# Planning the gathered rows first: a reordered routing stage between attention and experts

**Profile.** How to read it: one execution, slowest core, us unless ns; L and a number is a source line. 1 busy time by engine, 2 the same in 40 slices (tenths; PEclk the granted TensorE clock), 3 DMA queues, 4 the chain that set the end, 5 groups by cost and what they waited for, 6 DMA issues and landing times.

```text
span 982.0 us, 12954 instructions
## 1 busy us (share of the span) xinstructions
PE 894.2 (91%) x4491; PEld 612.6 (62%) x4491; DVE 476.7 (49%) x1162; ACT 359.5 (37%) x840; POOL 202.3 (21%) x305
## 2 busy tenths in 40 slices
PE   6999999999999999999988999989998777778998
PEld 5877878788787666645556678763332322223786
DVE  3364373736557489937887645641111112115562
ACT  3643342434343378853346533201111112114321
POOL 1233040504030134475610010010111011100100
PEclk9999999999999999999999999999999999999999
DMA  7335233332222331101401358799999999994511
GB/s 213 118 89 160 81 117 86 108 91 65 86 65 65 109 97 46 31 2 65 161 27 39 92 184 329 266 344 349 418 418 419 418 418 417 417 416 177 193 44 53
DMA packets 80085, 179.09 MB, mean 182 GB/s; under 512 B 16850, under 2 KB 32260, under 8 KB 80020
## 3 DMA queue, kind: packets, MB, share of 16 engines
q1 hardware_dynamic: 71556, 160.27, 45.1%
q0 software_dynamic: 7424, 17.98, 4.9%
q10 hardware_dynamic: 1040, 0.00, 0.1%
HBM read 163.92 MB, written 21.64 MB: 189 GB/s over the span
## 4 chain that ended last, share of the span: by engine, by line
PE 34%; DMA 15%; DVE 5%; issue 1%; ACT 1%; SPq 0%; DVEq 0%; ACTq 0%; POOLq 0%
DMA raw_e<-in_w_ei 12%; PE acc L676 6%; PE acc L804 5%; PE acc L1394 4%; PE acc L1431 4%; PE acc L692 3%; PE acc L1543 2%; DMA raw_e<-in_w_eo 2%; PE tp L1377 2%; PE acc L774 1%; PE acc L1504 1%; PE tp L1527 1%; PE tp L665 1%; DMA xg<-hn_rows,src_row 1%; PE acc L1606 1%
## 5 line engine op out<-in xcount | busy, mean ns | idle before, releaser
L1394 PE MATMUL acc<-whi,lhi 128*128 128x512 f32 (+2 forms) x432 | 169.9, 393 | 5.3 <-DVE wlo L1858 5.2
L1394 PE MATMUL acc<-wlo,lhi 128*128 128x512 f32 (+2 forms) x432 | 166.8, 386 | 0.0
L1394 PE MATMUL acc<-whi,llo 128*128 128x512 f32 (+2 forms) x432 | 166.8, 386 | 0.0
L676 PE MATMUL acc<-raw_e,xT 128*64 128x512 f32 x500 | 119.0, 605 | 28.7 <-DMA raw_e<-in_w_ei 27.3
L1649 ACT ACTIVATE whi<-raw,gcol 128x512 fp32r<-128x512 f32 (+2 forms) x96 | 61.5, 689 | 121.8 <-issue 115.2
L676 PEld LDWEIGHTS acc<-raw_e,xT 128*64 128x64 f32 x500 | 36.8, 138 | 106.6 <-issue 104.8
L1394 PEld LDWEIGHTS acc<-whi,lhi 128*128 128x128 f32 x432 | 82.2, 190 | 23.9 <-DVE wlo L1858 7.9
L1394 PEld LDWEIGHTS acc<-whi,llo 128*128 128x128 f32 x432 | 82.1, 190 | 16.7
L1394 PEld LDWEIGHTS acc<-wlo,lhi 128*128 128x128 f32 x432 | 82.1, 190 | 15.5
L1858 DVE SCALAR_TENSOR_TENSOR wlo<-raw,gcol,whi 128x512 fp32r<-128x512 f32 (+2 forms) x96 | 64.8, 716 | 48.0 <-ACT whi L1649 48.0
L1082 DVE TENSOR_TENSOR gg<-acc,gg 128x256 f32<-128x256 f32 x16 | 6.8, 425 | 133.3 <-ACT gg L827 133.3
(11 more groups left out here) (267 smaller groups left out, 1495.1 us busy)
## 6 DMA issues: line engine op xcount, KB each, us to landing
raw_e<-in_w_ei SPq DMA_DIRECT2D x125, 512.0 KB, 15.9
raw_e<-in_w_eo SPq DMA_DIRECT2D x64, 512.0 KB, 16.4
raw<-in_w_in SPq DMA_DIRECT2D x40, 512.0 KB, 3.6
raw<-in_w_out SPq DMA_DIRECT2D x8, 512.0 KB, 5.5
wp_raw<-in_w_ple_gate SPq DMA_DIRECT2D x8, 512.0 KB, 12.4
raw_e<-y_rows SPq DMA_DIRECT2D x4, 1024.0 KB, 8.3
va_rows<-raw POOLq DMA_DIRECT2D x12, 256.0 KB, 3.1
vh<-va_rows SPq DMA_DIRECT2D x8, 384.0 KB, 3.5
```

What stands on the lines that cost most here:

```text
L676: mm = pe.matmul(acc[rows, 0, :], xT[:, 2 * c + k, rows], tile_in(slots[2 * c + b])[:, 512 * k:512 * k + 512], start=(c == 0 and k == 0), ...
L1394: mm = pe.matmul(bank, x, W[w], start=(kk == 0 and x is hi and w == 0), stop=(kk == c.kt - 1 and x is lo))
```

**Starting point.**

| what | value |
|---|---|
| time, median of 3 runs | 985.11 us (982.26 to 986.87) |
| the profiled execution: its own time | 982.0 us, first to last instruction (the span of the page); the timed runs are other executions |
| busy: PE, DVE, ACT, POOL | 91%, 49%, 37%, 21% |
| DMA read and written, mean over the span | 189 GB/s |
| data moved in the slices from about 687 to 884 us | 416 to 419 GB/s |
| data moved from 634 to 654 us, 654 to 664, 664 to 674 | 388 and 416, 236, 293 GB/s |
| first filler of the routing stage (18 products on TensorE) | 638.60 to 646.62 us |
| rows planned: last `memset` before `routed` | ends at 651.04 us |
| first gather issued on POOL; xg landed on the chain | 652.06 us; 659.05 us |

**Computes.**

```python
def _hier_moe(x, w_rg, b_rg, w_re, b_re, w_ei, w_eo):
    n = x.shape[0]
    p_grp = jax.nn.softmax((x @ w_rg) + b_rg, axis=-1)
    p_top, g_sel = lax.top_k(p_grp, 1)                       # one of 4 groups
    le = ((x @ w_re) + b_re).reshape(n, N_GROUPS, EXP_PER_GROUP)
    le = jnp.take_along_axis(le, g_sel[:, :, None], axis=1)[:, 0]
    v_top, i_top = lax.top_k(le, TOP_K_IN_GROUP)             # two of its 8 experts
    w_top = jax.nn.softmax(v_top, axis=-1) * p_top
    e_id = g_sel * EXP_PER_GROUP + i_top
    gate = jnp.sum(jax.nn.one_hot(e_id, N_EXPERTS) * w_top[..., None], axis=1)
    y = jnp.zeros_like(x)
    for e in range(N_EXPERTS):                               # 32 experts, 1024 -> 2*256 -> 1024
        a, b = jnp.split(x @ w_ei[e], 2, axis=-1)
        y = y + gate[:, e:e + 1] * ((jax.nn.silu(a) * b) @ w_eo[e])
    return y
```

**Patch.** The plan is split. VectorE first makes only what the row numbers to gather need; the softmax weights, the destination rows, the gates, the block table and `n_blocks` follow. TensorE makes two products of ten steps (25 and 50 columns) where it made one (75 columns), and `routed` now counts two events: the first releases gather 0, the second the rest of the stage, TensorE's expert loop included. Small operations are merged or dropped (the start of an expert's extra blocks is one scan; empty slots come from an offset in `token`). The tables `in_block` and `ge` move: `in_block` from the gather buffer `xg` to `rt`. The row norm of the last tile goes behind its routing. The second filler grows from 16 to 24 products. The last store of `hn_rows` goes behind four loads of `w_ple_gate`, and the weight tile 27, the loads of `p` and gather 1 wait for gather 0 to land.

```diff
+    ROUTE_FILL = 24
+    EMPTY = 4.0 * NASSIGN
...
-            store_rows(TILES - 1)
             for k in range(3, 7):
                 gate_weights(k)
+            store_rows(TILES - 1)
             gate_weights(7)
...
-            sp.wait_ge(routed, 1)
+            sp.wait_ge(routed, 2)
+            sp.wait_ge(ld_xg[0], 16)
             fixed_tile(sp, PRELOADED - 1)
...
-                mm = pe.matmul(acc[:, 0, 0:3 * PAIRS], R["in_block"][:, n, :], R["what"][:, n, :], start=(n == 0),
+                mm = pe.matmul(acc[:, 0, 0:PAIRS], R["in_block"][:, n, :], R["what"][:, n, 0:PAIRS], start=(n == 0),
                                stop=(n == 2 * TILES - 1))
             mm.then_inc(plan_done, 1)
-            keep_busy(16, 1)
-            pe.wait_ge(routed, 1)
+            pe.wait_ge(plan_in, 3)
+            for n in range(2 * TILES):
+                mm = pe.matmul(acc[:, 2, 0:2 * PAIRS], R["in_block"][:, n, :], R["what"][:, n, PAIRS:3 * PAIRS],
+                               start=(n == 0), stop=(n == 2 * TILES - 1))
+            mm.then_inc(plan_done, 1)
+            keep_busy(ROUTE_FILL, 1)
+            pe.wait_ge(routed, 2)
...
-        R["in_block"] = big[:, 0:2 * TILES * P].rearrange("p (a b) -> p a b", b=P)
-        R["ge"] = big[:, 2 * TILES * P:2 * TILES * (P + PAIRS + 1)].rearrange("p (a b) -> p a b", b=PAIRS + 1)
+        R["in_block"] = rt[:, 2560:2560 + 2 * TILES * P].rearrange("p (a b) -> p a b", b=P)
+        R["ge"] = big[:, D:D + 2 * TILES * (PAIRS + 1)].rearrange("p (a b) -> p a b", b=PAIRS + 1)
...
+            link(dve.tensor_tensor_scan(R["startof"], R["step"], cnt[:, 0:NE], float(NE), ALU.add, ALU.add))
+            link(dve.scalar_tensor_tensor(R["later"], ranks[:, 0:TILES, :], float(SLOTS),
+                                          R["startof"].unsqueeze(1).broadcast_to([P, TILES, NE]), ALU.is_ge, ALU.mult))
...
+                dve.tensor_tensor(R["what"][:, part_, 0:PAIRS], R["oh_blk"][:, part_, :],
+                                  token[:, :, 0:1].broadcast_to([P, TILES, PAIRS]), ALU.mult).then_inc(plan_in, 1)
             dve.wait_ge(grp_exp, 1)
...
+            dve.wait_ge(plan_done, 1)
+            dve.tensor_scalar(src_row[:, 0:PAIRS], acc[:, 0, 0:PAIRS], EMPTY, None, ALU.add).then_inc(routed, 1)
+
+            dve.wait_ge(plan_in, 2)
             for j in range(2):
...
                 dve.scalar_tensor_tensor(what[:, :, PAIRS:2 * PAIRS], ohb, float(REAL * j), what[:, :, 0:PAIRS],
                                          ALU.mult, ALU.add)
-                dve.tensor_tensor(what[:, :, 2 * PAIRS:3 * PAIRS], ohb,
-                                  R["w"][:, j, :].unsqueeze(2).broadcast_to([P, TILES, PAIRS]),
-                                  ALU.mult).then_inc(plan_in, 1)
+                ins = dve.tensor_tensor(what[:, :, 2 * PAIRS:3 * PAIRS], ohb,
+                                        R["w"][:, j, :].unsqueeze(2).broadcast_to([P, TILES, PAIRS]), ALU.mult)
+            ins.then_inc(plan_in, 1)
...
+            dve.wait_ge(plan_done, 2)
+            link(dve.tensor_scalar(dst_row[:, 0:PAIRS], acc[:, 2, 0:PAIRS], EMPTY, None, ALU.add))
+            link(dve.tensor_copy(gate_of[:, 0:PAIRS], acc[:, 2, PAIRS:2 * PAIRS]))
             dve.sem_inc(routed, 1)
...
             gather(0)
+            pool.wait_ge(ld_xg[0], 16)
+            pool.wait_ge(routed, 2)
             gather(1)
...
                 if idx:
                     logits(idx - 1)
-                normal_rows(idx)
+                if idx < TILES - 1:
+                    normal_rows(idx)
             logits(TILES - 1)
+            normal_rows(TILES - 1)
             late_vector(dve, link)
```

More of the change, by code:

```diff
@@ L201, in trunk @@
         routing = ExitStack()
-        rt = sb("rt", [P, 3584], c=routing)
+        rt = sb("rt", [P, 3840], c=routing)
         routing.close()
@@ L815, in late_scalar @@
             act.activation(R["e2"], R["d2"], ACT.Exp).then_inc(exp2_out, 1)
-            act.wait_ge(routed, 1)
+            act.wait_ge(routed, 2)
             def tokens(i):
@@ L935, in trunk @@
                             ("idx", (2, TILES)), ("w", (2, TILES)), ("hot1", (2, TILES, NE)), ("hot", (TILES + 1, NE)), ("more", (NE, MORE)),
-                            ("cnt", (NE,)), ("cum", (NE,)), ("startof", (NE,)), ("later", (TILES, NE)), ("slot", (2 * TILES,)),
+                            ("cnt", (NE + 1,)), ("cum", (NE,)), ("startof", (NE,)), ("step", (NE,)), ("later", (TILES, NE)), ("slot", (2 * TILES,)),
                             ("nge", (2 * TILES,))):
@@ L959, in trunk @@
         at += (NBLK - NE) * NE
-        assert at <= 3584, at
+        assert at <= 2560, at
         def route_tile(dve, link, t, last):
@@ L992, in late_vector @@
                                               iota[:, 192:192 + NE])
+            dve.wait_ge(rank_done, 1)
+            ranks = acc[:, 5, 0:(TILES + 1) * NE].rearrange("p (t e) -> p t e", e=NE)
+            cnt = R["cnt"]
+            link(dve.tensor_tensor(R["more"], ranks[:, TILES, :].unsqueeze(2).broadcast_to([P, NE, MORE]),
+                                   io_slots[:, 1:].unsqueeze(1).broadcast_to([P, NE, MORE]), ALU.is_gt))
+            link(dve.tensor_reduce(cnt[:, 1:NE + 1], R["more"], AX.X, ALU.add))
@@ new lines, in late_vector @@
+            link(dve.tensor_tensor_scan(R["startof"], R["step"], cnt[:, 0:NE], float(NE), ALU.add, ALU.add))
+            link(dve.scalar_tensor_tensor(R["later"], ranks[:, 0:TILES, :], float(SLOTS),
+                                          R["startof"].unsqueeze(1).broadcast_to([P, TILES, NE]), ALU.is_ge, ALU.mult))
+            link(dve.tensor_tensor(R["later"], R["later"], io_e.unsqueeze(1).broadcast_to([P, TILES, NE]), ALU.add))
+            link(dve.scalar_tensor_tensor(R["slotbase"], R["later"], float(SLOTS), ranks[:, 0:TILES, :], ALU.mult,
+                                          ALU.add))
@@ new lines, in late_vector @@
+            for j in range(2):
+                ins = dve.tensor_tensor(R["hot1"][:, j, :, :], R["hot1"][:, j, :, :], R["slotbase"], ALU.mult)
+            link(ins)
+            link(dve.tensor_reduce(R["slot"], R["hot1"].rearrange("p j t e -> p (j t) e"), AX.X, ALU.add))
+            both = R["slot"].rearrange("p (j t) -> p j t", j=2)
+            link(dve.tensor_tensor(both, both, token[:, :, 2].unsqueeze(1).broadcast_to([P, 2, TILES]), ALU.add))
+            n2 = 2 * TILES
+            link(dve.tensor_tensor(R["ge"], io_pair.unsqueeze(1).broadcast_to([P, n2, PAIRS + 1]),
+                                   R["slot"].unsqueeze(2).broadcast_to([P, n2, PAIRS + 1]), ALU.is_le))
@@ new lines, in late_vector @@
+            dve.tensor_tensor(R["oh_blk"], R["ge"][:, :, 0:PAIRS], R["ge"][:, :, 1:PAIRS + 1], ALU.subtract)
+            link(dve.tensor_reduce(R["nge"], R["ge"][:, :, 1:PAIRS + 1], AX.X, ALU.add))
+            link(dve.scalar_tensor_tensor(R["slot"], R["nge"], -float(P), R["slot"], ALU.mult, ALU.add))
+            for j in range(2):
+                part_ = slice(j * TILES, j * TILES + TILES)
+                dve.tensor_tensor(R["in_block"][:, part_, :], R["slot"][:, part_].unsqueeze(2).broadcast_to([P, TILES, P]),
+                                  io128.unsqueeze(1).broadcast_to([P, TILES, P]), ALU.is_equal)
+                dve.tensor_tensor(R["what"][:, part_, 0:PAIRS], R["oh_blk"][:, part_, :],
+                                  token[:, :, 0:1].broadcast_to([P, TILES, PAIRS]), ALU.mult).then_inc(plan_in, 1)
@@ L999, in late_vector @@
             link(dve.tensor_tensor(R["w"][:, 0, :], R["d2"], R["gsum"], ALU.mult))
[L1000 to L1037, removed]
+            link(dve.tensor_tensor(R["w"][:, 1, :], R["w"][:, 0, :], R["e2"], ALU.mult))
+            dve.wait_ge(plan_done, 1)
@@ L1038, in late_vector @@
+            dve.tensor_scalar(src_row[:, 0:PAIRS], acc[:, 0, 0:PAIRS], EMPTY, None, ALU.add).then_inc(routed, 1)
+            dve.wait_ge(plan_in, 2)
             for j in range(2):
                 part_ = slice(j * TILES, j * TILES + TILES)
-                dve.tensor_tensor(R["in_block"][:, part_, :], R["slot"][:, part_].unsqueeze(2).broadcast_to([P, TILES, P]),
-                                  io128.unsqueeze(1).broadcast_to([P, TILES, P]), ALU.is_equal)
                 ohb, what = R["oh_blk"][:, part_, :], R["what"][:, part_, :]
-                tok = token[:, :, 0:1].broadcast_to([P, TILES, PAIRS])
@@ L1044, in late_vector @@
-                link(dve.tensor_tensor(what[:, :, 0:PAIRS], ohb, tok, ALU.mult))
                 dve.scalar_tensor_tensor(what[:, :, PAIRS:2 * PAIRS], ohb, float(REAL * j), what[:, :, 0:PAIRS],
                                          ALU.mult, ALU.add)
-                dve.tensor_tensor(what[:, :, 2 * PAIRS:3 * PAIRS], ohb,
-                                  R["w"][:, j, :].unsqueeze(2).broadcast_to([P, TILES, PAIRS]),
-                                  ALU.mult).then_inc(plan_in, 1)
+                ins = dve.tensor_tensor(what[:, :, 2 * PAIRS:3 * PAIRS], ohb,
```

(18 more changed lines are left out.)

**Forecast.** The expert weight stream, released by the first pair's start, was taken to set the end; +3.9 us for later transposes and -1.9 us for a faster first pair gave +2 to +2.5 us: 987.3 us, range 982.5 to 991.0.

**After the run.** Slower: a run takes 0.67% more time than it did.

The change takes 993.23 us (median of 8 runs, 987.3 to 997.65) against 985.6 us: ratio 1.0067, 95% interval 1.0045 to 1.0089. It is slower by two thirds of a per cent (all ratios here are the recorded ones; they are not quotients of the medians, which would be 1.0077). Run again beside the kernel before on another occasion, the ratio was 1.0067 again (1.0042 to 1.0092).

The account below looks back on a forecast made before the run.

Parts of the forecast that it names:

- The first term: On TensorE, second product and 24 fillers make transposes start near 663.1 instead of 659.19 us: +3.9 us.
- The second term: On TensorE, the 2.77 us gap vanishes, and the first pair takes 6.87 instead of 8.78 us: -1.9 us.
- From about 740 us the weight stream sets the end: Expert weights wait for the first pair's start, 661.21 us before; any shift there moves the end one for one.
- VectorE gains about 3 us on the row numbers: VectorE's routing path shrinks about 3 us; TensorE's first filler loses most, gather 0 near 650 instead of 652.06 us.
- The last store lands near 649 us: The last rows' store, behind four 0.5 MB loads (5 us), lands near 649 us, just not the limit.
- 24 fillers at 0.445 us each take 10.7 us: On TensorE behind the second product, ending at 652.4 us: 10.7 us of fillers, transposes near 663.1 us.
- The gap on TensorE ahead of the first pair vanishes: The 2.77 us gap, read as the cause of the slow first pair, goes: -1.9 us.
- the sum: Later transposes and the faster first pair on TensorE together: +2 to +2.5 us, no change by half a per cent.
- The prediction's slow case: Store lands late behind gate weights, gather 0 at 665.5 us, TensorE idles: near 991.5 us; slower given 0.23.

**Why it came out slower.**

**The main cause** is the longer filler: products whose results are not used, issued to keep TensorE working while it waits. The change put a second plan product and 24 fillers, instead of 16, ahead of the first expert pair in TensorE's queue, and TensorE did them first: in the profile of the change with a span of 991.0 us the rows had been gathered by 659.0 us, and TensorE came to them at 668.4. The expert weights can only stream on when the first pair has freed buffers, so the first such load went out at 672.30 instead of 664.79 us. With 8 fillers instead of 24 and everything else of the change kept, the kernel took 982.1 us and the loss was gone (ratio 0.9976, 0.9952 to 1.0, where the change had 1.0067). Compared at a mean granted clock of 0.993 or more, these 16 fillers are worth 7.3 us (981.1 against 988.3 us), and the change was 4.0 us slower than the kernel before: without them the split plan comes out even or slightly ahead, as its rows come earlier (the gather went out at 650.17 instead of 652.06 us). In the kernel before, whose filler waits for the gather anyway, 24 fillers instead of 16 cost nothing (985.58 against 985.52 us).

**The second cause is TensorE's clock.** Runs of the change with a mean granted clock of 0.993 or more are 4.0 us slower than such runs of the kernel before (988.3 against 984.4 us); over all runs it is 7.5 us. In the kernel before, TensorE reached the end of its filler 2.8 us before the gathered rows, and so that wait can take up part of a slower filler. In the change the chain from the last routing to the first pair lies on TensorE with hardly a break, so every half-clock stretch there is paid in full: runs below 0.993 lose 4.9 us against the others where the kernel before loses 2.5. In the profile of 991.0 us the last router product took 3.26 instead of 1.95 us, the second plan product 4.20 (2.62 in another profile of the change, of 986.0 us, with only one short such stretch) and the fillers 11.97. The split plan has a wait of 1.14 us between its products. In all four profiles without work in that gap the clock fell to 0.5 during or behind the second product; in both with four fillers in it, it stayed at 1.00. That is a clear pattern of six profiles; in time it gave 0.3% (ratio 1.0038 against 1.0067), with intervals that overlap. So the clock's share of the loss is read from the split of the runs and from the profiles; no edit shows it alone.

**The step that failed.** The prediction added +3.9 us for transposes that start near 663.1 us and took 1.9 us off for a faster first pair, +2 to +2.5 us in all. Over all runs it was +7.5 us. The first term was priced at full clock from end to end: in the profile of 991.0 us the second product started at 652.39 instead of 650.0 us, took 4.20 instead of 2.4 us, and the fillers took 11.97 instead of 10.7 us, 5.4 us together. The second term is not seen in the time: at high clock the change was 4.0 us slower (6 runs against 30), as the first term alone would have it.

**Point by point.**

- *From about 740 us the weight stream sets the end, so the start of the first pair counts one for one.* Right. Between 650 and 690 us the change missed 15.2 us of full stream against 7.8 before, with eight fillers 5.7; the spans are 9.0 us longer and 2.7 us shorter. The first pair started 9.1 us later and 1.7 us earlier.
- *VectorE gains about 3 us on the row numbers, of which TensorE's first filler lets only a part through.* Right. In the profile of the change with a span of 986.0 us, which had little of the low clock, the plan's first product starts at 645.61 instead of 646.66 us and `src_row` is there at 648.2. Measured from the last router product, VectorE has the plan's inputs ready 2.9 us earlier.
- *The last store lands near 649 us and is just not the limit.* The time was right by luck, and the limit was not right. The 5 us were for the loads ahead of it; with eight fillers the store landed at 649.26 us, 5.2 us later than before, but 3.0 of these are its later issue (636.95 instead of 633.98 us), since the norm that makes the rows was moved behind the last routing, which the prediction counted as a gain only; its way took 12.3 instead of 10.1 us. It released the gather 1.5 us after the plan was ready. In the change as it stands this costs nothing, since the gather still lands long before TensorE comes.
- *Behind the second product, 24 fillers at 0.445 us each take 10.7 us, so the transposes start near 663.1 us, whether or not the gather has landed.* The mechanism is right. The number came out in the profile of 986.0 us (663.44 us), partly by luck: its fillers, at half clock in part, took 11.92 us, and the second product started 0.9 us earlier than forecast. In size the term failed, as above: with more of the stage at half clock the transposes came at 668.4 us.
- *The gap on TensorE ahead of the first pair vanishes and gives 1.9 us back.* Right on TensorE, not seen in the time. The first pair went from 8.78 to 7.09 us, 1.7 us, and in the profile of 986.0 us the second pair starts 2.5 us later than before, as the sum had it. The end came 4.0 us later all the same, near the 4.2 us by which the first pair started later, and 3.7 of them are missing from the weight stream by 690 us already (298 against 337 GB/s from 650 us on). In the kernel before with 24 fillers instead of 16 the first pair was faster by the same 1.7 us, and the time did not move. Why the stream does not get this back stays open.

So the predicted 987.3 us is near the runs at a high clock (988.3 us), with one term too favourable. The likeliest run is another: 14 of 20 had the low clock (24 of 54 in the kernel before), at a median of 993.2 us. The prediction's slow case, 991.5 us by a store that delays the gather to 665.5 us, is near that time but not what happened: the rows were there by 659.0 us.

The Trainium skill (TensorE: Matmul & The Clock Gate, section What's actually happening) says that the clock's activity window runs freely and does not reset when a kernel starts, and that the point at which the clock changes varies for that reason. The runs fit: the same kernel had mean clocks from 0.985 to 0.996 and times from 986.2 to 997.7 us; that the window is the reason, no run here shows. On the store, the Trainium skill (DMA: Bandwidth & Descriptors, section Queues, rings and completion order) says that each DMA engine consumes descriptors in ring order. The runs fit this but do not price the store's place: it took 9.5 to 12.3 us behind the four loads of 0.5 MB, and ahead of them 10.1 us right behind the expert tiles and 5.1 us when it came 7.4 us after them.

**What to carry to other kernels.**

Filler work that keeps TensorE awake stands in its queue: it should end by the time the data it waits for has landed, and when anything ahead of it moves, its length has to be set anew from the profile, by the wait that is left before the first useful instruction: with eight fillers 1.29 us were left, and the first pair still ran at 7.09 us. When one wait is split in two, the new gap between them needs work as much as the old one, or the clock may fall behind it. And where a stage becomes TensorE's alone, price it at the clock its runs really get, and compare kernels at equal clock. Moving an operation out of one engine's way also moves whatever waits for its result: here the postponed norm sent the last store 3 us later.

**What the runs showed of the hardware.**

A gap of 0.83 us on TensorE (ahead of the last router product) was followed by about 7 us at half clock in the profile of the change with a span of 991.0 us, and by none in the profile of the same kernel with a span of 986.0 us, nor in the kernel before, with the same gap and the same work ahead of it. Windows of TensorE in the kernel before, against those of the change above:

```profile
630.00:632.00 2.00, 1.17 (x12) 1.00 0.93 356
632.00:634.00 2.00, 2.00 (x16) 1.00 1.02 401
```

With the kernel unchanged, the mean granted clock of a run and its time went together: 988.3 us at 0.993 or more, 993.2 us below it.
